# Two transformer blocks on one core: 512-column gate products with halves added by VectorE, and inverse roots spread by transposes

## Chip, cores and metric

The kernel runs on one core of one Trainium2 chip. The metric is the device time of one launch in microseconds; less is better. Products are made on TensorE (PE) into PSUM banks of 512 columns; VectorE (DVE), ScalarE (ACT) and GpSimd (POOL) work beside it, and SyncE (SP) issues nearly all transfers.

## The reference

x is 256 tokens by 1024, everything is float32. Two blocks follow each other:

```
xn = rmsnorm(x, mix_norm)
h = xn @ w_in                                  # 1024 x 6216
ya = rg_lru(conv4(lru_x)) * gelu(lru_gate) @ w_lru_br
yb = top-64 sparse attention (8 heads, 2 kv heads, index scores) @ w_attn_br
x = x + (sigmoid(gate_a) * ya + sigmoid(gate_b) * yb) @ w_out
x = x + (gelu(conv3(rmsnorm(x) @ w_up[:, :3072])) * (rmsnorm(x) @ w_up[:, 3072:])) @ w_down
x = x + sigmoid(rmsnorm(x) @ w_ple_gate) * (p @ w_ple_proj)

x = x + 0.5 * swiglu(rmsnorm(x))               # 1024 -> 2 x 2816 -> 1024
u = rmsnorm(x, mix_norm_2); proj = u @ w_mix_in_2   # 1024 x 5120
y_a = banded attention (8 heads); y_b = differential attention (4 heads) * norm
g_a, g_b = split(sigmoid(proj[gates] + b_gate_2))
x = x + (g_a * (y_a @ w_branch_a) + g_b * (y_b @ w_branch_b)) @ w_o
x = rmsnorm(x + 0.5 * swiglu(rmsnorm(x)))
```

## The kernel before

**Precision and units.** A float32 product is made of three rounded (fp32r) ones: high x high, weight high x input low, weight low x input high. A weight passes in units of 128 x 2048 (8 row tiles of 128, 256 output columns); a ring of three slots holds the raw weight, its rounded part `wh` and its residual `wl`. For each unit SP loads it (L393), ACT rounds it (`round_unit`, L567), DVE makes the residual (`rest_unit`, L1213), PE multiplies. Each engine's order is written out by hand; semaphores count units. Loads of slot u wait for the residual of unit u-3, roundings for the product of unit u-3 (down projections use half slots, six deep). The activations, transposed (1024 features in 8 tiles of 128 x 256 tokens), stand beside their residuals in `parts`, so that high and low are 512 consecutive columns.

**Two forms of product.** `half_pair` (L1854), `three` (L1795 to 1797) and `tokens` (L1915 to 1917) issue three products of 256 columns for each row tile and half of a unit; both halves share one bank, in a ring of three banks (`bank`), and one reader takes the finished bank. `both_halves` (L1820, L1825) issues one product of 512 columns (weight high x [high, low]) and one of 256 (weight low x high) for each, into a bank for each half; ACT then copies the low columns (L925 in the up projections) and DVE adds them to the main ones (L1606). The down projections do the same within one bank (L2310, L2313).

**Order.** First mixer: index keys KI, QI0, QI1 (units 0 to 2, on the unscaled x times the gain), K, V, four Q, LRU inputs and gates, RI, GA, GB; branches YB and YA (units 27 to 34, L1795 by `hidden_pair`); WO. Then the up projection UP1 with convolution (24 units, 39 to 62), DN1 (63 to 86), the per-layer embedding PR and PG, UP2 and DN2. Second mixer: units QA to GB' (138 to 157, called e = 0 to 19), the last eight of them (e = 12 to 19) the gates; attention of the two kinds is put between units by the table MIX2; branches BA, BB, then WO2, UP3, DN3, the last norm and four stores.

**Norms.** The sum of squares goes through ACT's square root; DVE takes the reciprocal and writes a diagonal matrix (`norm_diag`, L1225 and L1227), and PE multiplies a matrix of ones by it in full float32 (`spread_inv`, L1993), so that each partition has the 256 inverse roots; ACT copies them (L595). Keys (`head_diag`, `key_spread`, L2007) and the second mixer's eight heads (`ob_spread`, L2400) do this with 512 columns.

**Queues that the change touches.** ACT, start: mix gain by DMA (L624), sums of squares of x (L614), scaled copies of x (L621), unit 0 rounded, one half (by column) of unit 1, more squares, the other half, square root (L638), unit 2. ACT, later: the small functions Exp and Ln of the LRU's and the attention's parameters (L665 to L672) stand ahead of the rounding of unit 5. DVE: `choose(0)` (L1372 to L1379) stands ahead of the residual of unit 8. DVE in UP1, iteration r: add halves (L1606), scale (L1618), product r-1 (L1645), two taps (L1635), residual of unit r+3:

```
add_halves(r, i)
if with_conv:
    scale_unit(r, i)
if r or not isinstance(i, int):
    product(r - 1, i)
if with_conv:
    other_taps(r, i)
...
rest_unit(U[name] + r + 3, i)
```

ACT in UP1: copy the low halves (L925), activation r-1 (L940), rounding of unit r+3 (L567), first tap (L947). POOL splits each product into high and low (L1151, L1153). The third piece of DN1's first column waits for each of these splits in turn.

## Time and profile before

| | |
|---|---|
| median of 3 runs | 1054.02 us (1053.19 to 1055.79) |
| the profiled execution | 1054.05 us |
| its span, first to last instruction | 1052.2 us, 18502 instructions |
| granted TensorE clock, mean | 0.999 |
| busy: PE, DVE, ACT, POOL | 99%, 73%, 55%, 17% |
| HBM | 177 GB/s over the span |

The sum of durations on PE says little, as products overlap in their records: a 256-column product has a record of 0.28 us and the next starts 0.12 us later. Distances between starts are what a sequence takes. A row of a timeline merges neighbours of one line; the number in brackets is the engine's idle time before it and what ended it.

### The profile page before, as it was taken

Reading aid. Unit: us, or ns where it says so; the run is one execution under the profiler, and the core shown is the slowest. Engines: PE = TensorE matmul, PEld = TensorE weight load, DVE = VectorE, ACT = ScalarE, POOL = GpSimd, SP = SyncE. Lnnn points to the kernel's source line nnn. Section 1 sums busy time; section 2 is a strip of 40 time slices with the busy share of each in tenths; the row PEclk is TensorE's granted clock in tenths of the full one; section 3 lists DMA queues with packets and bytes.
Section 4 is the critical chain, followed back from the end, with each engine's and each line's share of the span. In section 5 each row is a group of like instructions: output and inputs, shape, how many; then the busy total and the mean of one; then the engine's idle time right before and its main releaser. Section 6 shows DMA issues by size and latency. Waiting matters only on the chain.

```text
span 1052.2 us, 18502 instructions
## 1 busy us (share of the span) xinstructions
PE 1041.7 (99%) x7126; PEld 961.1 (91%) x7126; DVE 771.0 (73%) x947; ACT 580.2 (55%) x808; POOL 183.4 (17%) x209
## 2 busy tenths in 40 slices
PE   9999999999999999999999999999999999999998
PEld 7899999999888888899888888999999998888887
DVE  5799875658899996558878866575665688878653
ACT  5835799445665555367544454446565455454442
POOL 0300001222312121012222220010000222222210
PEclk9999999999999999999999999999999999999999
DMA  8745366755667667466776476654434557665761
GB/s 252 224 142 163 121 194 197 246 165 160 182 178 195 172 183 208 123 208 190 203 196 194 141 212 173 209 192 160 161 122 163 158 159 201 194 180 143 215 186 40
DMA packets 289747, 186.97 MB, mean 178 GB/s; under 512 B 6703, under 2 KB 286326, under 8 KB 289686
## 3 DMA queue, kind: packets, MB, share of 16 engines
q1 hardware_dynamic: 289566, 186.02, 60.0%
q8 instruction: 44, 0.72, 0.3%
q14 instruction: 17, 0.14, 0.0%
q10 hardware_dynamic: 120, 0.09, 0.0%
HBM read 184.94 MB, written 1.08 MB: 177 GB/s over the span
## 4 chain that ended last, share of the span: by engine, by line
PE 80%; DVE 11%; issue 3%; ACT 3%; DMA 1%; SPq 1%; DVEq 0%; ACTq 0%
PE psum L1854 20%; PE psum L1820 16%; PE psum L2310 10%; PE psum L1825 9%; DVE wl L1213 5%; PE psum L2313 5%; PE psum L1795 4%; PE psum L1796 4%; PE psum L1797 4%; DVE logit L1635 1%; DVE page_x L1606 1%; DMA raw<-in_w_in 1%; ACT logit L947 1%; DVE page_x L1618 1%; PE psum L1802 1%
## 5 line engine op out<-in xcount | busy, mean ns | idle before, releaser
L1213 DVE TENSOR_TENSOR wl<-raw,wh 128x2048 fp32r<-128x2048 f32 (+3 forms) x210 | 415.5, 1996 | 103.1 <-ACT wh L567 102.8
L567 ACT ACTIVATE wh<-raw 128x2048 fp32r<-128x2048 f32 (+3 forms) x211 | 329.9, 1583 | 47.9 <-PE psum L1797 36.1
L1820 PE MATMUL psum<-parts,wh 128*128 128x512 f32 x1114 | 267.6, 391 | 0.0
L1854 PE MATMUL psum<-parts,wh 128*128 128x256 f32 x1376 | 251.1, 286 | 1.6 <-DVE wl L1213 0.9
L1820 PEld LDWEIGHTS psum<-parts,wh 128*128 128x128 f32 x1114 | 204.5, 188 | 39.9 <-DVE wl L1213 0.5
L1854 PEld LDWEIGHTS psum<-parts,wh 128*128 128x128 f32 x1376 | 213.8, 192 | 5.0 <-issue 2.5
L1854 PE MATMUL psum<-parts,wl 128*128 128x256 f32 x688 | 192.0, 283 | 0.0
L1825 PEld LDWEIGHTS psum<-parts,wl 128*128 128x128 f32 x1114 | 143.7, 191 | 6.0
L1825 PE MATMUL psum<-parts,wl 128*128 128x256 f32 x1114 | 145.5, 283 | 0.0
L1854 PEld LDWEIGHTS psum<-parts,wl 128*128 128x128 f32 x688 | 130.9, 192 | 0.0
L2310 PE MATMUL psum<-parts,wh 128*128 128x512 f32 x476 | 120.3, 393 | 1.5 <-DVE wl L1213 1.5
L925 ACT ACTIVATE page_q<-psum 128x512 f32<-128x512 f32 x68 | 40.4, 594 | 124.7 <-PE psum L1825 124.5
L2310 PEld LDWEIGHTS psum<-parts,wh 128*128 128x128 f32 x476 | 85.4, 189 | 17.4 <-DVE wl L1213 1.9
L1795 PE MATMUL psum<-parts,wh 128*128 128x256 f32 x324 | 92.8, 287 | 0.1
L1797 PE MATMUL psum<-parts,wl 128*128 128x256 f32 x324 | 91.7, 283 | 0.0
L1796 PE MATMUL psum<-parts,wh 128*128 128x256 f32 x324 | 91.7, 283 | 0.0
L1151 POOL CAST parts<-page_g 128x256 f32 x68 | 39.8, 585 | 290.7 <-DVE page_g L1645 290.7
L1606 DVE TENSOR_TENSOR page_x<-psum,page_q 128x512 f32<-128x512 f32 x68 | 46.7, 687 | 36.2 <-ACT page_q L925 36.2
L2313 PEld LDWEIGHTS psum<-parts,wl 128*128 128x128 f32 x476 | 65.4, 190 | 4.9
L2313 PE MATMUL psum<-parts,wl 128*128 128x256 f32 x476 | 66.9, 282 | 0.0
L1153 POOL TENSOR_TENSOR parts<-page_g,parts 128x256 f32 x68 | 62.1, 913 | 12.0 <-POOL parts L1151 11.8
L1795 PEld LDWEIGHTS psum<-parts,wh 128*128 128x128 f32 x324 | 62.1, 192 | 0.6 <-issue 0.5
(253 smaller groups left out, 1128.4 us busy)
## 6 DMA issues: line engine op xcount, KB each, us to landing
raw<-in_ffn_w_in SPq DMA_DIRECT2D x88, 512.0 KB
raw<-in_w_in SPq DMA_DIRECT2D x24, 1024.0 KB
raw<-in_w_up SPq DMA_DIRECT2D x48, 512.0 KB
raw<-in_w_mix_in SPq DMA_DIRECT2D x20, 1024.0 KB
raw<-in_ffn_w_out SPq DMA_DIRECT2D x32, 448.0 KB
raw<-in_w_down SPq DMA_DIRECT2D x24, 512.0 KB
raw<-in_ffn_w_out SPq DMA_DIRECT2D x16, 512.0 KB
raw<-in_w_attn_br SPq DMA_DIRECT2D x4, 1024.0 KB
```

What stands on the lines that cost most here:

```text
L567: act.activation(place(wh, u), place(raw, u), ACT.Copy).then_inc(rounded, 1)
L1153: pool.tensor_tensor(low, src, high.bitcast(F32), ALU.subtract).then_inc(lo_done, 1)
L1213: dve.tensor_tensor(place(wl, u), place(raw, u), place(wh, u).bitcast(F32), ALU.subtract).then_inc(rest, 1)
L1606: dve.tensor_tensor(page_x[:, 2 * j:2 * j + 2, :], main_part(RING_BASE[j]), page_q[:, 2 * j:2 * j + 2, :], ALU.add).then_inc(read_d, 1)
L1795: mm(ps, w, high, start=first, stop=False)
L1796: mm(ps, w, low, start=False, stop=False)
L1797: return mm(ps, wl[:, slot, w0:w0 + P], high, start=False, stop=last)
L1820: mm(banks[base + s], wh[:, u % RING, w:w + P], both[:, t0 + k, :, :].rearrange("p h t -> p (h t)"), start=(k == 0), stop=False)
L1825: ins = mm(banks[base + s][:, 0:T], wl[:, u % RING, w:w + P], both[:, t0 + k, 0, :], start=False, stop=(k == K - 1))
L1854: ins = mm(bank(group(u))[:, s * T:(s + 1) * T], w, (low if j == 1 else high)[:, t0 + k, :], start=(k == 0 and j == 0), stop=(k == K - 1 a ...
L2310: mm(ps, wh[:, u % RING, w0 + k * P:w0 + k * P + P], hidden[:, k0 + k, :, :].rearrange("p h t -> p (h t)"), start=(k0 + k == 0), stop=False)
L2313: ins = mm(ps[:, 0:T], wl[:, u % RING, w0 + k * P:w0 + k * P + P], hidden[:, k0 + k, 0, :], start=False, stop=(k0 + k == sum(pieces) - 1))
```

## The change

It has these parts; the rest of the diff renames semaphores and views.

1. **Gates of the second mixer** (e = 12 to 19): `gate_unit` makes each half of a unit in a bank of its own, from the ring of three banks: eight products of 512 columns, then eight of 256. ACT copies the low columns to `pT` or `kt1`, DVE adds, and ACT takes the tanh of the sum one unit later (`gate_tanh`), in place of straight out of the bank. Three roles of the banks' waits follow from it.
2. **Branches of the first mixer**: seven of eight units by `both_halves` over pairs of banks (3,4), (5,6), (1,2); ACT copies the low parts to `logit`, DVE adds, then gates. The last unit stays in three products.
3. **Spreads**: DVE takes only the reciprocal; PE transposes `rms[:, i]`, read 128 times, with the identity: two transposes for a norm, four for the keys, eight for the heads, in place of products with a diagonal.
4. **Start**: the token half i = 1 of x is issued by ACT (two transfers) and not by SP; QI0's weight comes in two transfers, by row tiles 0 to 3 and 4 to 7, and is rounded and multiplied in these parts; the squares of x come after these roundings; the first spread stands one step later; five warming products and not four.
5. **Small functions** (Exp, Ln) stand behind the rounding of unit 8 and no longer ahead of that of unit 5.
6. **Residual of unit 8** ahead of `choose(0)`.
7. **UP1**: in the last two iterations (r = 22 and 23) the residual comes first, ahead of the addition of halves.
8. **Stores**: the second halves of the output are issued by ACT.

```diff
+            def gate_tanh(e):
+                h = 2 * (e - 12)
+                act.wait_ge(half_added, h + 2)
+                act.activation(gate_tile(h), gate_tile(h), ACT.Tanh, bias=param("b_gate_2", h), scale=0.5)
+                act.activation(gate_tile(h + 1), gate_tile(h + 1), ACT.Tanh, ...).then_inc(read_a, 1)
...
+                    if e > 12:
+                        gate_tanh(e - 1)
+                    for s in range(2):
+                        h = 2 * (e - 12) + s
...
+                        act.activation(gate_low(h), gate_bank(h)[:, T:2 * T], ACT.Copy).then_inc(half_low, 1)
...
+                if e >= 12:
+                    for h in (2 * (e - 12), 2 * (e - 12) + 1):
+                        dve.wait_ge(half_low, h + 1)
+                        dve.tensor_tensor(gate_tile(h), gate_bank(h)[:, 0:T], gate_low(h), ALU.add).then_inc(half_added, 1)
...
+            def gate_unit(e):
+                u = U["QA"] + e
+                unit_ready(u)
+                for s in range(2):
+                    h = 2 * (e - 12) + s
+                    if h < 3:
+                        pe.wait_ge(read_a, READ_BY["A"][group(U["QA"]) + 9 + h + 1])
+                    else:
+                        pe.wait_ge(half_added, h - 2)
+                    for k in range(K):
+                        mm(gate_bank(h), wh[...], hx[:, 16 + k, :, :].rearrange("p h t -> p (h t)"), start=(k == 0), stop=False)
+                    for k in range(K):
+                        ins = mm(gate_bank(h)[:, 0:T], wl[...], hx[:, 16 + k, 0, :], start=False, stop=(k == K - 1))
+                    ins.then_inc((half_done, mm_done)[s], 1)
...
+            def gated_sum(n, page):
+                m, g = n % 4, group(U["YB"]) + n
+                both = logit[:, n % 4, :]
+                dve.wait_ge(branch_low, n + 1)
+                dve.tensor_tensor(both..., main_part(BRANCH_BASE[n]), both..., ALU.add).then_inc(read_d, 1)
+                dve.wait_ge(read_d, READ_BY["D"][g + 1])
+                dve.scalar_tensor_tensor(out=part, in0=part, scalar=1.0, in1=both, op0=ALU.add, op1=ALU.mult).then_inc(branch_done, 1)
...
-                diag = root[:, 0:T].rearrange("p (i t) -> p i t", i=2)
-                dve.tensor_tensor(diag, ident..., rms..., ALU.mult).then_inc(diag_done, 1)
+                dve.reciprocal(rms[:, :], rms[:, :]).then_inc(inv_ready, 1)
...
-                pe.wait_ge(diag_done, n + 1)
-                mm(stat_bank[:, 0:T], ones[:, 0:P], root[:, 0:T], start=True, stop=True).then_inc(inv_done, 1)
+                pe.wait_ge(inv_ready, n + 1)
+                for i in range(2):
+                    ins = pe.transpose(stat_bank[:, i * P:(i + 1) * P], rms[:, i:i + 1].to_broadcast([P, P]), ident[:, :])
+                ins.then_inc(inv_done, 1)
...
             find_top(0, range(8))
+            rest_unit(8)
             choose(0)
-            rest_unit(8)
...
+                    rest_first = with_conv and r >= n_hidden - 2
+                    if rest_first:
+                        rest_unit(U[name] + r + 3, i)
                     add_halves(r, i)
...
-                    rest_unit(U[name] + r + 3, i)
+                    if not rest_first:
+                        rest_unit(U[name] + r + 3, i)
...
             gained_high(4, 4)
-            round_half(1, 0, early_round)
+            act.wait_ge(early_loaded, 16)
+            act.activation(early_part(wh, 0), early_part(raw, 0), ACT.Copy).then_inc(early_round, 1)
+            act.wait_ge(loaded[0][1], LOADED)
+            act.activation(early_part(wh, 1), early_part(raw, 1), ACT.Copy).then_inc(rounded, 1)
+            square_tokens(0)
             square_tokens(1)
-            round_half(1, 1, rounded)
```

## Rows read from the trace of the kernel before

**Rows 1.** The page, part 1: busy time, share and instructions of each engine.

```profile
PE 1041.7 (99%) x7126; PEld 961.1 (91%) x7126; DVE 771.0 (73%) x947; ACT 580.2 (55%) x808; POOL 183.4 (17%) x209
```

**Rows 2.** Windows of the branches, L1795 alone: stretch, us, PE, PEld, clock, DMA.

```profile
184.61:230.69 46.08, 36.22 (x128) 24.46 (x128) 1.00 0.64 208
```

**Rows 3.** The same of L1820 in the second up projection's steady part.

```profile
529.46:596.26 66.80, 45.80 (x192) 35.28 (x193) 1.00 0.65 181
```

**Rows 4.** The same of L2310 in the first down projection, sixteen pieces.

```profile
402.49:447.15 44.66, 32.05 (x128) 22.99 (x129) 1.00 0.60 168
```

**Rows 5.** Timeline of DVE at the mixer's unit 13 (start, us, instruction, wait).

```profile
767.54 2.29 DVE L1213 TENSOR_TENSOR wl<-raw,wh 128x2048 fp32r<-128x2048 f32 x1 [0.19 <-ACT wh L567]
```

**Rows 6.** Timeline of PE around one spread, and around the heads' spread.

```profile
681.34 0.60 PE L1993 MATMUL psum<-root,ones 128*128 128x256 f32 x2
...
682.01 0.28 PE L1854 MATMUL psum<-parts,wl 128*128 128x256 f32 x1
...
819.41 1.88 PE L2400 MATMUL psum<-page_y,ones 128*128 128x512 f32 x4
...
821.25 0.28 PE L1796 MATMUL psum<-parts,wh 128*128 128x256 f32 x1
```

**Rows 7.** Timeline of PE, transposes at the start and of the attention's tiles.

```profile
5.03 1.63 PE L2036 MATMUL psum<-ident,page_x 128*128 128x128 f32 x8
...
758.83 1.04 PE L2140 MATMUL psum<-ident,logit 128*128 128x128 f32 x8
```

**Rows 8.** Timelines of DVE and PE where the second branch starts.

```profile
822.39 1.36 DVE L1454 TENSOR_TENSOR parts<-page_q,parts 128x512 fp32r<-128x512 f32 x3
...
824.00 0.28 PE L1795 MATMUL psum<-parts,wh 128*128 128x256 f32 x1
```

**Rows 9.** Timelines of DVE and PE around the stop at 64.7.

```profile
61.19 0.29 DVE L1372 TENSOR_SCALAR page_y<-page_y,top 128x128 f32<-128x128 f32 x1
...
65.73 0.50 PE L1854 MATMUL psum<-parts,wh 128*128 128x256 f32 x2 [0.93 <-DVE wl L1213]
```

**Rows 10.** Timelines of PE and ACT around the stop at 41, and later.

```profile
41.36 0.83 PE L2001 MATMUL psum<-ones,logit 128*128 128x1 f32 x6 [0.31 <-ACT logit L747]
...
38.89 1.90 ACT L567 ACTIVATE wh<-raw 128x2048 fp32r<-128x2048 f32 x1
...
57.40 0.60 ACT L681 ACTIVATE logit<-psum 128x512 f32<-128x512 f32 x1 [3.91 <-PE psum L1854]
```

**Rows 11.** Timelines of four engines at UP1's end; windows of L2310.

```profile
387.50 0.68 DVE L1606 TENSOR_TENSOR page_x<-psum,page_q 128x512 f32<-128x512 f32 x1
...
391.97 0.68 DVE L1606 TENSOR_TENSOR page_x<-psum,page_q 128x512 f32<-128x512 f32 x1
...
394.72 1.79 DVE L1213 TENSOR_TENSOR wl<-raw,wh 128x1024 fp32r<-128x1024 f32 x1
396.43 0.41 DVE L1645 TENSOR_TENSOR page_g<-page_x 128x256 f32<-128x256 f32 x1
...
390.69 1.05 ACT L567 ACTIVATE wh<-raw 128x1024 fp32r<-128x1024 f32 x1
...
397.02 0.40 POOL L1151 CAST parts<-page_g 128x256 f32 x1 [1.59 <-DVE page_g L1645]
...
396.57 2.33 PE L2310 MATMUL psum<-parts,wh 128*128 128x512 f32 x8 [1.39 <-DVE wl L1213]
...
389.00:399.69 10.69, 6.47 (x24) 4.28 (x25) 1.00 0.80 210
```

**Rows 12.** Timelines of ACT, DVE and PE where unit 2 begins.

```profile
14.61 1.90 ACT L567 ACTIVATE wh<-raw 128x2048 fp32r<-128x2048 f32 x1
...
16.55 2.29 DVE L1213 TENSOR_TENSOR wl<-raw,wh 128x2048 fp32r<-128x2048 f32 x1
...
19.61 0.40 PE L1854 MATMUL psum<-parts,wh 128*128 128x256 f32 x2
```

**Rows 13.** Windows at the stores: five engines, clock, DMA share, GB/s.

```profile
1048.75:1051.25 2.50, 0.00 (x0) 0.00 (x0) 0.00 (x0) 0.00 (x0) 0.00 (x0) 0.88 1.03 385
```

More of the change, by code:

```diff
@@ L594, in copy_inv @@
                 act.wait_ge(inv_done, n + 1)
-                act.activation(root[:, T:2 * T], stat_bank[:, 0:T], ACT.Copy).then_inc(inv_copied, 1)
+                act.activation(root[:, :], stat_bank[:, 0:T], ACT.Copy).then_inc(inv_copied, 1)
             def norm_high(n):
@@ L601, in norm_high @@
                     act.activation(high[:, t0 + k, :], squares[:, k, :], ACT.Copy).then_inc(xh_done, 1)
-            def round_half(u, s, signal):
-                act.wait_ge(loaded[0][u], LOADED)
-                part = [t[:, u, :].rearrange("p (k n) -> p k n", n=256)[:, :, s * P:(s + 1) * P] for t in (wh, raw)]
-                act.activation(part[0], part[1], ACT.Copy).then_inc(signal, 1)
             def square_tokens(h):
@@ L874, in _ @@
             y_high(1)
-            for u in range(U["YB"], U["WO"]):
-                round_unit(u + 2)
+            for n in range(8):
+                round_unit(U["YB"] + n + 2)
+                if n < 7:
+                    group_done(group(U["YB"]) + n)
+                    if n >= 4:
+                        act.wait_ge(branch_done, n - 3)
+                    act.activation(logit[:, n % 4, :].rearrange("p (a t) -> p a t", a=2), low_part(BRANCH_BASE[n]),
+                                   ACT.Copy).then_inc(branch_low, 1)
             def merged_high(n, page):
@@ L1087, in _ @@
                 act.activation(xtok[:, 0, h * 512:(h + 1) * 512], fin_banks[2 * h][:, :], ACT.Copy, scale=rms[:, 0:1]).then_inc(fin_copied, 1)
+            o = out[0].rearrange("(i p) d -> p i d", p=P)
+            for i in range(2):
+                act.wait_ge((fin_copied, fin_copied_d)[i], 2)
+                act.dma_start(o[:, i, 512:1024], xtok[:, i, 512:1024]).then_inc(stored, 16)
         @block.gpsimd
@@ L1388, in _ @@
             add_scores(3)
-            head_diag(0, root[:, :])
+            head_inverse(0)
             rest_unit(7)
@@ L1845, in unit_ready, with half_pair @@
                 pe.wait_ge(rest, u + 1 + 3 * i3)
-            def half_pair(u, s, passes=(0, 1, 2), before=None, high=xh, low=xl, t0=0, final=2):
-                for k in range(K):
+            def half_pair(u, s, passes=(0, 1, 2), before=None, high=xh, low=xl, t0=0, final=2, ks=range(K)):
+                for k in ks:
                     if before:
@@ L2004, in key_spread @@
             def key_spread():
-                pe.wait_ge(hdiag, 1)
-                mm(stat_bank[:, :], ones[:, 0:P], root[:, :], start=True, stop=True).then_inc(hinv, 1)
+                pe.wait_ge(head_ready, 1)
+                for j in range(4):
+                    ins = pe.transpose(stat_bank[:, j * P:(j + 1) * P], hrms[:, j:j + 1].to_broadcast([P, P]), ident[:, :])
+                ins.then_inc(hinv, 1)
             def qk_stat(n):
@@ L2397, in ob_spread @@
             def ob_spread():
-                pe.wait_ge(hdiag, 2)
-                for n, bank in ((5, stat_bank), (6, turn_bank)):
-                    mm(bank[:, :], ones[:, 0:P], ob_diag[:, (n - 5) * 512:(n - 4) * 512], start=True, stop=True).then_inc(hinv, 1)
+                pe.wait_ge(head_ready, 2)
+                for n, bank in ((0, stat_bank), (4, turn_bank)):
+                    for j in range(4):
+                        ins = pe.transpose(bank[:, j * P:(j + 1) * P], hrms[:, n + j:n + j + 1].to_broadcast([P, P]), ident[:, :])
+                    ins.then_inc(hinv, 1)
             branch(U["BA"], 0, ob_stat)
```

186 lines of the change are left out of this document (114 added, 72 removed).

## The prediction

> **What bounds the kernel.** I read the page first: TensorE (PE) is busy 99% of a span of 1052.2 us, VectorE (DVE) 73%, ScalarE (ACT) 55% [rows 1]. So a change is worth what it takes out of PE's own stream, or what it takes out of the few places where PE stops. The profiled execution took 1054.05 us, 1.85 over its span; the median of the runs is 1054.02, so a sum against either is the same.
>
> Since products overlap in their records, I count PE by the distance between starts, not by durations. A unit in three 256-column products for each (row tile, half) takes 46.08 / 8 = 5.76 us, 0.120 for a product [rows 2]. A unit with one 512-column and one 256-column product over two alternating banks takes 66.80 / 12 = 5.57 [rows 3]. With a tile's products one after the other in a single bank, as in the down projections, 16 pieces of 8 pairs take 44.66, so 0.349 for a pair and 5.59 for 16 pairs [rows 4]. The columns are 768 either way; what is saved is a product's fixed part.
>
> Then the waits: PE waits visibly in only a handful of places, which I take below with the queue of the engine that it waits for.
>
> **Branches of the first mixer.** Seven of eight units go from 5.76 to 5.57: 7 x 0.19 = 1.3, say -1.4 with the eighth's shorter surroundings left at nothing. The new work is one ACT copy of 512 columns and one DVE add (about 0.7) for each unit; before, a unit held about 1.9 of ACT and 3.0 to 3.7 of DVE in 5.76, so both fit. They are behind PE by less than a unit and banks are three pairs deep. Without that cover each unit would cost some 1.3 more.
>
> **Gates of the second mixer.** Eight units of 16 pairs in single banks: 8 x (5.76 - 5.59) = -1.4. The ring is now of half units: half h may start when half h-3 was copied by ACT and added by DVE. I walked the queues from unit to unit. DVE's next residual runs from 767.54 for 2.29 [rows 5], the two adds of unit 13 (0.42 each) come behind it, the first of them done at about 770.1; PE wants that bank for the second half of unit 14, at about 770.4. That is 0.3 to spare, the tightest; later ones have 0.4 to 0.9. ACT's tanhs run a unit later, before the copies (0.8 for two). I cost this at nothing, with 0 to 1.5 as bounds. ACT's copy of turned tiles comes 0.4 earlier, which helps the attention.
>
> **Roots spread by transposes.** Before, a spread is a product of full precision: from its start at 681.34 two ordinary 256-column products (0.12 each) later PE is at 682.01, so it costs 0.67 - 0.24 = 0.43. The two 512-column ones cost 821.25 - 819.41 - 0.12 = 1.72, 0.86 each [rows 6]. Eight transposes in a row, two tiles of the attention, occupy 1.04 us, about 0.12 each, with a first one of 0.2 [rows 7]. The new transposes have the same form; only their weights are one column read 128 times, which no row shows. Two cost 0.24 to 0.33, four 0.48, eight 0.97. That is -0.15 at each of five places (-0.7; the sixth is in the start), -0.4 for the keys, and 0.75 less on PE for the second attention's output. Bounds: 0.11 for each (-0.2 at a place) and the 0.2 of cold ones at the start, 1.63 us for eight [rows 7], where nothing is saved. The removed diagonals are DVE time off the path: PE was not waiting for them, as the spread stands behind other products.
> The Trainium skill, "TensorE: Matmul & The Clock Gate", Part 4, PE-mode transpose, speaks against this: it gives about 275 ns for a 128x128 transpose inside a kernel, mostly access latency. By that figure the five pairs cost 0.6 and the keys 0.2 more than the products they replace, instead of 1.1 less. The row of eight back-to-back transposes is nearer to this code, since a latency that is paid once is hidden in a row of them.
>
> Of the 0.75 little is kept. The branch that follows starts at 824.00, and the last of the three splits that it needs ends at 822.39 + 1.36 = 823.75 [rows 8]; that chain hangs on a residual whose rounding PE released earlier, not on the spread. So the next wait is met after 0.2: -0.2.
>
> **The stop at 64.7.** PE waits 0.93 for a residual, 1.1 with the restart; DVE has spent 61.19 to 63.4 on the choice of keys first [rows 9]. The residual now goes ahead (its rounding ended at 53.5), and the next one then comes 1.2 before PE. The choice is needed only at 90. -1.1.
>
> **The stop at 41.** PE waits 0.31 for the square of the keys, 0.5 with the record's edges. ACT's rounding ahead of it starts at 38.89, after 3.4 us of small functions with two table loads [rows 10]. These move to behind a rounding that ends at about 53.5, where ACT idles 3.91 before 57.40 [rows 10]; they take that idle time nearly whole, and one more table load of 1.28 comes with the next root, while the one at 44.8 goes. If the cover were gone, up to 1.3 would show. -0.5.
>
> **The end of the up projection with convolution.** This is where I expect the opposite of what a first look says. PE waits 1.39 at 396.57 for residual 65 [rows 11], 0.15 at 392.1 for 64, and small amounts for split tiles: together 10.69 - 3 x 2.79 = 2.3 over the first three pieces, 389.00 to 399.69 [rows 11]. The change moves these two residuals ahead of the addition of their iteration. But DVE is the bound of this stage (5.71 for an iteration against 5.57), and the last product needs POOL's split too. New order: residual 64 at 387.50, 1.2 us (1.79 in the row, beside POOL), addition 22 at 388.7. Its work lasts 394.72 - 391.97 = 2.75, to 391.45. Only then can ACT activate and round weight 65: in the trace 0.43 behind the taps (they end at 391.97 less a residual's 1.71, so 390.26, and the rounding starts at 390.69), so 391.9 to 392.95. DVE idles 1.5 us there, then residual 65 to 394.2, addition 23 to 396.95, activation, product at 397.45, POOL's cast 0.18 behind its end (396.84 to 397.02 in the row), 398.05. From the cast's start to the end of PE's third piece the trace has 399.69 - 397.02 = 2.67: 400.7. That is 1.0 later than 399.69; with 1.79 for each residual 2.0 later. I take +1.1. The other end is that all 2.3 goes.
>
> **The start.** Half of x and half of the first query weight arrive on their own; ACT postpones the squares. But all of this ends in the residual of unit 2. Before: ACT rounds it 14.61 to 16.5, DVE 16.55 to 18.85, PE takes it up at 19.61 [rows 12]. In the new order ACT has the same list ahead of that rounding (two squares of 1.25, eight scaled copies, three roundings) and the sum of squares waits for it: it comes at about 15.1, DVE ends at 19.35. PE would be there at 18.2 and waits. -0.2, with -1.0 (transfers and ACT's waits shrink by all that PE gains) and +0.5 (the fifth warming product, 0.43, pushes the first transposes) as bounds. SP's queue is two issues shorter and one longer.
>
> **The stores.** Four transfers on two queues instead of one. In 1048.75 to 1051.25 the DMA engines are 1.03 busy at 385 GB/s [rows 13], so issue isn't what holds them: 0 (bounds -0.4, +0.3).
>
> **Sum**: -1.4 -1.4 -0.7 -0.4 -0.2 -1.1 -0.5 +1.1 -0.2 = -4.8. 1054.05 - 4.8 = 1049.2.
>
> **Rivals.**
> The two moved residuals do what they are for: for it speaks the wait of 1.39 that is put down to that residual alone; against it the two queues above. Then -2.3 in place of +1.1: 1045.8. Chance 0.17.
> Transposes with a repeated column go at 0.2 each: the five pairs and the keys give nothing, 1.1 less gain, 1050.3. By the Trainium skill's 275 ns of the same section, about 1051.1. Chance 0.10.
> A new stop beside these (branches, the start, the halves' ring at its bound of 1.5): some 1.8 back, 1051. Chance 0.13.
> Slower: the ring of half units becomes the bound of the gates. The place is each half's wait for its add; the price is that the copy stands behind a rounding and two tanhs on ACT (1.9 + 0.8) and the add behind a residual (2.29), against 2.79 for a half. If they came in the worst order PE would lose about 1 us in each of 13 halves: -4.8 + 13 = +8, 1062. It decides once adds come over 0.3 later than I have them, and beats the gain at 0.4 a half. Against it: the queues walked above, and 14 us of slack of residuals in this stage. Chance 0.05.
> That the change doesn't do what it says: the forms of the products are plain in it; 0.
> My forecast holds the other 0.55.
>
> **Numbers.** About 0.3%, 3.2 us, is what a measurement of this kernel can tell from no change, so faster is below 1050.9. The forecast (0.55, nearly all of it), the first rival (0.17) and half of the second lie there: 0.77. Within 0.3%: 0.17. Slower: 0.06. The range has the forecast's bounds and the first rival at its lower end, the restored stops at its upper: 1045.5 to 1051.8.
>
> **What the new profile would show.** Seven branch units at 5.57 and gates at 5.6 to 5.7 a unit; no wait of PE at 41 and 64; two transposes with under 0.35 between their neighbours; in the up projection's last iterations an idle stretch of DVE of about 1.5 us ahead of residual 65, and PE's third down piece ending about 1 us later relative to the stage's end. A wait of PE at the second branch's start below 0.6. I am wrong if that idle stretch is absent, if waits for the added halves appear, or if the gates' pitch in one bank isn't 0.349 a pair.

## The result, and the profile after

The changed kernel takes 1051.8 us against 1053.9 for the kernel before on the same chips: the ratio is 0.9978, 95% interval 0.9971 to 0.9985, a gain of 2.3 us (2.1 between the medians). The interval leaves out 1, but the gain is below the 0.3% from which the prediction counts a change as faster. 4.8 were forecast.

The span went from 1052.2 to 1050.2 us. The page's first part, as in [rows 1]:

```profile
PE 1037.2 (99%) x6894; PEld 948.7 (90%) x6894; DVE 776.7 (74%) x962; ACT 588.9 (56%) x831; POOL 183.8 (18%) x209
```

It shows nothing of the cause. I laid PE's starts in the two traces side by side, product by product, and noted how far the changed kernel is ahead at each place:

| place (time of after) | ahead by | of it new here | forecast |
|---|---|---|---|
| unit 2, 19.63 | 0.0 | 0.0 | 0.2 |
| scores, 41.87 | 0.54 | stop at 41 gone: 0.54 | 0.5 |
| unit 5, 44.08 | -0.60 | **new stop: -1.14** | 0 |
| unit 8, 64.80 | 0.93 | keys' spread 0.45, stop at 64.7: 1.06 | 0.4, 1.1 |
| end of branches, 228.40 | 2.29 | 1.35 | 1.4 |
| DN1 starts, 386.89 | 2.11 | **new stop at 231: -0.38**; spread 0.2 | 0.15 |
| fifth piece of DN1, 402.57 | -0.08 | **-2.19** | -1.1 |
| gates start, 752.42 | 0.55 | three spreads: 0.63 | 0.45 |
| gates end, 807.12 | 1.79 | 1.24 | 1.4 |
| end | 2.05 | heads' spread 0.1, one spread 0.2 | 0.35 |

Of it the products gave what was forecast, within 0.2, and the spreads a little more. The windows of the seven branch units, 5.57 each, beside 5.76 in [rows 2] (columns: stretch, us, PE, PEld, clock, DMA share, GB/s); then PE in unit 8, which follows the stop at 64.7, around a spread, in the first unit of the gates, and around the heads' spread:

```profile
183.67:222.64 38.97, 26.72 (x112) 20.48 (x112) 1.00 0.66 218
```

```profile
63.99 0.95 PE L2072 MATMUL psum<-ones,logit 128*128 128x1 f32 x8
64.80 0.48 PE L1922 MATMUL psum<-parts,wh 128*128 128x256 f32 x2
...
681.01 0.38 PE L2063 MATMUL psum<-ident,rms 128*128 128x128 f32 x2
681.15 0.48 PE L1922 MATMUL psum<-parts,wh 128*128 128x256 f32 x2
681.47 0.28 PE L1922 MATMUL psum<-parts,wl 128*128 128x256 f32 x1
...
752.42 2.14 PE L2443 MATMUL psum<-parts,wh 128*128 128x512 f32 x8
...
758.13 1.04 PE L2215 MATMUL psum<-ident,logit 128*128 128x128 f32 x8
...
817.61 1.03 PE L2501 MATMUL psum<-ident,hrms 128*128 128x128 f32 x8
...
822.01 0.39 PE L1861 MATMUL psum<-parts,wh 128*128 128x256 f32 x1 [0.49 <-DVE parts L1495]
```

Unit 8 no longer carries the wait of [rows 9]. From the spread's start to the third product are 0.46 us, less 0.24 for two products: two transposes cost 0.22, where the product of [rows 6] cost 0.43. A unit of the gates takes 5.71 from its first product to the next work (752.42 to 758.13); in the kernel before the same distance was 5.86 (752.97 to 758.83, [rows 7]). The heads' eight take about 0.9 instead of 1.7, and PE then waits 0.49 for the second branch's input, so that little is kept, as forecast from [rows 8].

**The stop at the first norm.** DVE, ACT, POOL and PE of after. The long rows of POOL are single splits of one tile:

```profile
38.85 2.88 DVE L1260 TENSOR_TENSOR wl<-raw,wh 128x2048 fp32r<-128x2048 f32 x1 [0.49 <-ACT wh L591]
...
27.78 1.91 ACT L591 ACTIVATE wh<-raw 128x2048 fp32r<-128x2048 f32 x1 [7.28 <-DMA raw<-in_w_in]
...
36.91 1.90 ACT L591 ACTIVATE wh<-raw 128x2048 fp32r<-128x2048 f32 x1
...
34.32 8.68 POOL L1152 TENSOR_TENSOR parts<-page_y,parts 128x256 fp32r<-128x256 f32 x5 [32.41 <-ACT parts L625]
...
39.53 2.78 POOL L1152 TENSOR_TENSOR parts<-page_y,parts 128x256 fp32r<-128x256 f32 x1
...
42.27 0.73 POOL L1152 TENSOR_TENSOR parts<-page_y,parts 128x256 fp32r<-128x256 f32 x1
...
42.63 0.38 PE L2189 MATMUL psum<-vals 64*128 64x256 f32 x1
44.08 0.48 PE L1922 MATMUL psum<-parts,wh 128*128 128x256 f32 x2 [1.07 <-issue]
```

In the kernel before, POOL's five splits take less and start earlier:

```profile
32.83 6.63 POOL L1105 TENSOR_TENSOR parts<-page_y,parts 128x256 fp32r<-128x256 f32 x5 [30.91 <-ACT parts L601]
```

ACT rounds unit 5 at 36.91, right behind the norm, as the small functions are gone from there ([rows 10]: 38.89). So DVE's residual of unit 5 falls into POOL's splits. The fourth of these, begun at 39.53, lasts 2.78 instead of 0.73 and ends 0.6 after the residual does at 41.72; the residual in turn takes 2.88 instead of 2.29. The Trainium skill, "SBUF — State Buffer", section "SBUF: two separate sides", says that VectorE with two operands in SBUF and GpSimd take one pair of ports by an exclusive lock, for the whole instruction; these rows agree: the fourth split ends 0.58 after the residual, where one alone takes 0.73, and the residual, which starts beside the third split (38.83 to 39.57, inside the long row), lasts 0.59 longer than alone. Then the fifth split follows, and PE goes on 1.09 us after its end.

**The end of the up projection.** The rows that answer to [rows 11], of DVE, ACT, POOL and PE:

```profile
383.61 2.94 DVE L1260 TENSOR_TENSOR wl<-raw,wh 128x1024 fp32r<-128x1024 f32 x2
386.47 0.68 DVE L1664 TENSOR_TENSOR page_x<-psum,page_q 128x512 f32<-128x512 f32 x1
...
390.73 1.23 DVE L1260 TENSOR_TENSOR wl<-raw,wh 128x1024 fp32r<-128x1024 f32 x1 [1.43 <-ACT wh L591]
391.87 0.68 DVE L1664 TENSOR_TENSOR page_x<-psum,page_q 128x512 f32<-128x512 f32 x1
...
389.65 1.04 ACT L591 ACTIVATE wh<-raw 128x1024 fp32r<-128x1024 f32 x1
...
394.61 0.72 POOL L1200 TENSOR_TENSOR parts<-page_g,parts 128x256 f32 x1 [0.18 <-POOL parts L1198]
395.79 0.40 POOL L1198 CAST parts<-page_g 128x256 f32 x1 [0.46 <-DVE page_g L1703]
...
395.38 0.50 PE L2391 MATMUL psum<-parts,wh 128*128 128x512 f32 x1 [1.36 <-POOL parts L1200]
397.15 0.79 PE L2391 MATMUL psum<-parts,wh 128*128 128x512 f32 x1 [1.26 <-POOL parts L1200]
397.74 1.91 PE L2394 MATMUL psum<-parts,wl 128*128 128x256 f32 x8
399.45 2.34 PE L2391 MATMUL psum<-parts,wh 128*128 128x512 f32 x8
```

Two residuals in a row, an idle stretch of DVE of 1.43 ahead of residual 65, and the last cast 8.90 after the down projection's start, against 8.02 before: this is the walk of the prediction. What it didn't have stands in PE's rows: PE stops twice, for each of the last two splits, and the eight products from 397.74 take 1.71 instead of 0.95. The windows of after (stretch, us, PE, PEld, DVE, ACT, POOL, clock, DMA share, GB/s):

```profile
393.00:396.00 3.00, 1.52 (x6) 0.69 (x4) 2.32 (x7) 1.85 (x3) 1.49 (x3) 1.00 0.63 182
396.00:397.50 1.50, 0.35 (x1) 0.35 (x2) 0.53 (x2) 1.49 (x3) 0.91 (x2) 0.74 0.00 1
397.50:398.50 1.00, 1.00 (x5) 0.90 (x5) 0.85 (x1) 1.00 (x3) 0.00 (x0) 0.50 0.00 0
398.50:400.00 1.50, 1.50 (x8) 1.40 (x7) 1.50 (x3) 1.01 (x2) 0.00 (x0) 0.50 0.02 5
```

The granted clock is 0.50, the 1.2 GHz level, after two stops, and is back at the full one (2.4 GHz) after 400.

### The profile page after: what moved, and what is told of

Same layout as the page of the kernel before. It is cut to its first block, busy times and chain, and to the rows that moved or that the text cites. A ratio compares the mean times of both kernels' runs of the same rounds, so it can differ in the third digit from the quotient of the medians.

```text
span 1050.2 us, 18083 instructions
## 1 busy us (share of the span) xinstructions
PE 1037.2 (99%) x6894; PEld 948.7 (90%) x6894; DVE 776.7 (74%) x962; ACT 588.9 (56%) x831; POOL 183.8 (18%) x209
## 3 DMA queue, kind: packets, MB, share of 16 engines
q10 hardware_dynamic: 696, 1.14, 0.3%
## 4 chain that ended last, share of the span: by engine, by line
PE 83%; DVE 10%; ACT 3%; issue 3%; DVEq 0%; DMA 0%; ACTq 0%; POOL 0%; POOLq 0%
PE psum L1886 19%; PE psum L1922 18%; PE psum L2391 10%; PE psum L1891 10%; PE psum L2394 5%; DVE wl L1260 5%; PE psum L2443 3%; PE psum L1861 2%; PE psum L1863 2%; PE psum L1862 2%; DVE logit L1693 2%; PE psum L2446 1%; DVE page_x L1664 1%; ACT logit L979 1%; DVE page_x L1676 1%
## 5 line engine op out<-in xcount | busy, mean ns | idle before, releaser
L1886 PE MATMUL psum<-parts,wh 128*128 128x512 f32 x1226 | 294.1, 391 | 0.0
L1886 PEld LDWEIGHTS psum<-parts,wh 128*128 128x128 f32 x1226 | 224.9, 188 | 43.8 <-DVE wl L1260 0.5
L1922 PE MATMUL psum<-parts,wh 128*128 128x256 f32 x1120 | 203.3, 285 | 1.9 <-issue 1.1
L1922 PEld LDWEIGHTS psum<-parts,wh 128*128 128x128 f32 x1120 | 173.9, 192 | 3.6 <-issue 2.1
L1891 PEld LDWEIGHTS psum<-parts,wl 128*128 128x128 f32 x1226 | 158.0, 191 | 6.5
L1891 PE MATMUL psum<-parts,wl 128*128 128x256 f32 x1226 | 160.0, 283 | 0.0
L1922 PE MATMUL psum<-parts,wl 128*128 128x256 f32 x560 | 156.0, 283 | 0.0
L2391 PE MATMUL psum<-parts,wh 128*128 128x512 f32 x476 | 121.0, 394 | 2.6 <-POOL parts L1200 2.6
L957 ACT ACTIVATE page_q<-psum 128x512 f32<-128x512 f32 x68 | 40.4, 594 | 125.2 <-PE psum L1891 125.0
L1922 PEld LDWEIGHTS psum<-parts,wl 128*128 128x128 f32 x560 | 106.4, 192 | 0.0
L2391 PEld LDWEIGHTS psum<-parts,wh 128*128 128x128 f32 x476 | 85.9, 190 | 18.4 <-POOL parts L1200 3.4
L2394 PEld LDWEIGHTS psum<-parts,wl 128*128 128x128 f32 x476 | 66.3, 193 | 4.9
L2394 PE MATMUL psum<-parts,wl 128*128 128x256 f32 x476 | 67.7, 285 | 0.0
L1861 PE MATMUL psum<-parts,wh 128*128 128x256 f32 x212 | 60.9, 287 | 0.6 <-DVE parts L1495 0.5
L1862 PE MATMUL psum<-parts,wh 128*128 128x256 f32 x212 | 60.0, 283 | 0.0
L1863 PE MATMUL psum<-parts,wl 128*128 128x256 f32 x212 | 60.0, 283 | 0.0
L1013 ACT ACTIVATE page_y<-x 128x256 f32<-128x256 f32 x24 | 9.9, 412 | 70.1 <-DVE x L1750 61.8
```

Of the source, the lines that this page charges most:

```text
L1861: mm(ps, w, high, start=first, stop=False)
L1862: mm(ps, w, low, start=False, stop=False)
L1863: return mm(ps, wl[:, slot, w0:w0 + P], high, start=False, stop=last)
L1886: mm(banks[base + s], wh[:, u % RING, w:w + P], both[:, t0 + k, :, :].rearrange("p h t -> p (h t)"), start=(k == 0), stop=False)
L1891: ins = mm(banks[base + s][:, 0:T], wl[:, u % RING, w:w + P], both[:, t0 + k, 0, :], start=False, stop=(k == K - 1))
L1922: ins = mm(bank(group(u))[:, s * T:(s + 1) * T], w, (low if j == 1 else high)[:, t0 + k, :], start=(k == 0 and j == 0), stop=(k == K - 1 a ...
```

## The experiments

All are compared with the kernel before on their own chip. Medians differ by about 1 us from chip to chip, so the ratios count; their intervals are 1.0 to 1.4 us to either side, and a difference under 1 us between two versions is read from their traces.

| version | median us | ratio to before | interval |
|---|---|---|---|
| e1_rest_behind | 1048.99 | 0.9945 | 0.9932 to 0.9957 |
| e2_functions_back | 1051.89 | 0.9979 | 0.9970 to 0.9988 |
| e3_pool_four | 1051.24 | 0.9967 | 0.9955 to 0.9980 |
| e4_old_start | 1050.71 | 0.9960 | 0.9947 to 0.9972 |
| f1_only_65 | 1050.04 | 0.9959 | 0.9946 to 0.9972 |
| f2_clock_kept | 1050.26 | 0.9966 | 0.9954 to 0.9978 |
| f3_both | 1048.11 | 0.9939 | 0.9926 to 0.9952 |
| f4_merged_early | 1047.98 | 0.9939 | 0.9927 to 0.9951 |
| g1_x_two_queues | 1048.63 | 0.9948 | 0.9934 to 0.9961 |
| g2_weight_halves | 1048.33 | 0.9944 | 0.9931 to 0.9958 |
| g3_choose_first | 1048.53 | 0.9948 | 0.9935 to 0.9962 |
| g4_spread_twice | 1050.60 | 0.9964 | 0.9950 to 0.9977 |
| h1_one_wait | 1051.43 | 0.9967 | 0.9955 to 0.9980 |
| h2_one_wait_best | 1047.33 | 0.9931 | 0.9917 to 0.9944 |
| h3_old_pairs | 1050.61 | 0.9963 | 0.9949 to 0.9977 |

### Residuals 64 and 65

```diff
-                    rest_first = with_conv and r >= n_hidden - 2
+                    rest_first = False
```

> The changed kernel, but in the convolving up projection residuals 64 and 65 go behind the addition of their iteration again, as in the kernel before. Theory: moved ahead, they delayed the additions, and with them POOL's last splits; the stop of PE in the third down piece (2.6 us in two waits, and then products at the pitch of the lower clock) is theirs. So the third down piece ends 10.7 us after the stage's start again, not 12.6 to 12.9, the granted clock stays at 1.00 there, and the time is 2.2 us below the changed kernel, about 1049.6. Rival: the residuals ahead are what they should be and the delay comes from a stage that begins 2.1 us earlier against its transfers: then PE stops for 1.39 us for residual 65 as well as for the splits, and the time is 1052 or more.

PE and the windows of this version:

```profile
395.59 1.91 PE L2391 MATMUL psum<-parts,wh 128*128 128x512 f32 x7 [0.83 <-DVE wl L1260]
397.95 0.51 PE L2391 MATMUL psum<-parts,wh 128*128 128x512 f32 x1 [0.45 <-POOL parts L1200]
```

```profile
388.59:399.25 10.66, 9.21 (x50) 7.41 (x49) 10.36 (x16) 7.51 (x11) 4.81 (x6) 1.00 0.82 215
```

The three pieces take 10.66 against 12.56, at full clock. PE waits for residual 65 again and still is done 1.9 earlier: the moved residuals removed one wait and made a longer one. In time the version is 3.5 below the changed kernel by the ratios, which agrees with 2.2 within their intervals. Its profiled execution shows something else as well: behind the same stop of 1.1 us at 43 the clock fell to 0.50 for 3 us here, and not in after:

```profile
44.60:47.60 3.00, 3.00 (x17) 3.00 (x16) 2.79 (x6) 2.79 (x7) 1.16 (x1) 0.50 0.72 251
```

From the pair behind that stop to the start of the down projection this execution takes 1.5 us longer than after (344.32 against 342.81). A stop of this length thus costs 1.5 more in one execution, and nothing in another.

Next, `r >= n_hidden - 1`, so that only residual 65 is ahead:

> The changed kernel, but only residual 65 goes ahead of its addition, residual 64 stays behind. Theory: what POOL splits last decides the third down piece. Residual 64 behind its addition takes the first of the two delays away: the split of hidden tile 22 comes as early as with both behind. Residual 65 ahead still delays addition 23, so the last split ends 0.9 to 1.2 later than with both behind, 8.6 to 8.9 after that tile's stage... counted from the start of the down projection 10.2 to 10.5 us, and the third piece ends 11.6 to 12.0 after that start if the clock holds (12.5 if it falls), against 10.66 with both behind. About 1050.0. Rival: residual 65 alone takes its own wait of PE away (1.0 us) and costs nothing: then the third piece ends at 10.0 or less and the time is below the version with both behind.

The three pieces with what PE waits ahead of the fourth take 11.24, below the 11.6 to 12.0 expected and 0.6 over both behind. Part of the theory fell: the last split ends 9.31 after the start, exactly as in e1_rest_behind, where the split before it took 1.82 instead of 0.74 beside DVE's residual. The activation of the last tile is 1.1 later, though, and so is ACT's rounding of unit 66 behind it, for which PE waits 0.58 ahead of the fourth piece: all of the 0.6. The rival, 10.0 or less, fell too.

### The clock

```diff
+                                    if name == "DN1" and k >= 6:
+                                        for _ in range(6):
+                                            mm(stat_bank[:, T:2 * T], wh[...], wh[...], start=True, stop=True)
                                     pe.wait_ge(lo_done, lows + k0 + k + 1)
```

> The changed kernel with six products of 256 columns more, into a bank that nobody reads, ahead of each of the waits for the last two split tiles in the third piece of the first down projection (0.72 us each, inside waits of 1.5 us). They add nothing to the result. Theory: of the 12.56 us of the first three pieces 1.0 is the fall of the granted clock to the 1.2 GHz level after two stops in a row, 0.33 more follows in the fourth piece. With PE busy half of each stop the granted clock stays at 1.00, the third piece ends 1.3 us after the last split instead of 2.3, and the time is 1.0 to 1.3 below the changed kernel in executions where that one falls, 1050.6. Rival: the clock falls for another reason, or the slow products are slowed by something else (weights late, a port): then the third piece ends 2.3 after the last split as before, and the time is unchanged.

PE and the windows of the first three pieces and the fourth:

```profile
395.47 0.50 PE L2395 MATMUL psum<-parts,wh 128*128 128x512 f32 x1 [0.72 <-POOL parts L1200]
395.80 0.88 PE L2392 MATMUL psum<-wh 128*128 128x256 f32 x6
397.23 0.50 PE L2395 MATMUL psum<-parts,wh 128*128 128x512 f32 x1 [0.56 <-POOL parts L1200]
397.57 1.11 PE L2398 MATMUL psum<-parts,wl 128*128 128x256 f32 x8
399.10 2.06 PE L2395 MATMUL psum<-parts,wh 128*128 128x512 f32 x8 [0.42 <-DVE wl L1260]
```

```profile
386.90:399.10 12.20, 10.51 (x62) 8.90 (x61) 8.86 (x18) 7.31 (x11) 3.70 (x6) 1.00 0.74 187
399.10:401.96 2.86, 2.86 (x17) 2.54 (x17) 2.83 (x4) 0.49 (x1) 0.00 (x0) 1.00 0.55 167
```

The clock stays at 1.00 and the eight products take 0.95 again. But the fourth piece now meets residual 66, later for the same reason as in f1_only_65, and waits 0.58; the lower clock had hidden that. So of the 2.2 lost here the clock is 0.6 (12.56 + 3.12 - 12.20 - 2.86), half of what I had put down to it, and 1.5 is the rest (12.20 - 10.69): 0.9 for the later splits and 0.6 for residual 66.

That the added products change nothing else is seen in e3_pool_four, which has the code of after in this stage and whose clock didn't fall behind the same two stops (1.41 and 1.27). Its windows of the three pieces and the fourth are those of f2_clock_kept:

```profile
386.47:398.65 12.18, 9.09 (x50) 7.29 (x49) 8.84 (x18) 7.31 (x11) 3.71 (x6) 1.00 0.76 192
398.65:401.53 2.88, 2.88 (x17) 2.54 (x18) 2.85 (x4) 0.49 (x1) 0.00 (x0) 1.00 0.64 177
```

In the four other executions with this code (after, e2_functions_back, e4_old_start, h1_one_wait) the clock fell there, and the fourth piece ends 15.69 to 16.57 after the stage's start against 15.05: the fall costs 0.6 to 1.5.

### The stop at the first norm

> The changed kernel, but ScalarE's small functions with their two table loads stand behind the first norm again. Theory: in the changed kernel the residual of unit 5 came forward into POOL's splits of the first norm and stretched them (8.68 us for five against 6.63). With the functions back POOL takes about 6.6 us again and ends at 41.0, and what PE waits for is the square of the keys and the residual of unit 5, both 1.5 us later than in the kernel before, as the norm itself is: its first pair of unit 5 starts at 44.8 to 45.0 instead of 44.08, so +0.8, about 1052.6. Rival: POOL's time has nothing to do with the residual beside it: it stays at 8.7 us and ends at 43.

POOL takes 6.63 again and ends at 40.4: the collision theory holds. The pair starts at 44.43, 0.4 over the changed kernel and 0.4 less than expected, as all of this execution is 0.5 earlier; PE stops 1.8 at 40.4, for the square of the keys. In time it equals the changed kernel (ratios 0.9979 and 0.9978), so taking the move back alone gains nothing.

```diff
-POOL_LOWS = {0: 5, 2: 3, 4: 5}
-LATE_BEFORE = {0: 0, 2: 3, 4: 8}
+POOL_LOWS = {0: 4, 2: 3, 4: 5}
+LATE_BEFORE = {0: 0, 2: 4, 4: 9}
```

> The changed kernel, but POOL splits four tiles of the first norm instead of five, and VectorE four instead of three. Theory: the stop of 1.19 us at 42.6 waits for POOL's fifth split alone; POOL's four end at about 41, VectorE's residual of unit 5 comes 0.4 later, at about 42, ahead of PE. The stop goes, the pair of unit 5 starts at 42.9 to 43.0, and the time is 1.1 us below the changed kernel, 1050.7. Rival: the stop waits for the residual of unit 5 or the square of the keys: then it stays, 0.4 longer, 1052.2.

Half wrong. Four splits take POOL 8.30 us, nearly as long as five (8.68). Two of them are the long ones, the first beside DVE's scalings (4.19, was 3.86) and the third beside its residual (2.77); what is saved is a short one of 0.7, and DVE's longer list takes back 0.3 of that. POOL ends at 42.82, the pair starts at 43.65, 0.43 earlier.

The old start (all of x and the whole weight by SP, squares and halves as before):

> The changed kernel with the start of the kernel before: all of x and the whole first query weight by SyncE's queue, squares in their old places, halves by columns, four warming products. Theory: the new start gains nothing at the residual of unit 2 (19.6 either way) and puts SyncE's loads of units 4 and 5 off by 0.5 to 1.5 us, which makes the first norm 1.5 us late. With the old start the norm comes at 31.8, POOL's splits end at about 41.4 even when stretched, the stop at 42.6 goes, and the time is 1.1 to 1.2 us below the changed kernel, 1050.6. Rival: the load is late for another reason; then the norm still comes at 33.3 and the time stays at 1051.8 or rises by 0.2.

POOL and PE:

```profile
32.89 8.68 POOL L1151 TENSOR_TENSOR parts<-page_y,parts 128x256 fp32r<-128x256 f32 x5 [30.98 <-ACT parts L623]
42.57 0.50 PE L1920 MATMUL psum<-parts,wh 128*128 128x256 f32 x2
```

The norm is at 31.9 and POOL's splits, still 8.68 long, end at 41.6. No stop is left, and the pair starts at 42.57, 1.5 earlier than in after. So the stop needs the late norm (1.5 us). That it needs the collision too (2.0 us of POOL) is worked out and not run: with splits of 6.63 from 34.32 on POOL would be done at 40.95, 2 us ahead of PE. The late norm goes back to the load of unit 4, which lands late. The two parts of the new start, apart:

> f3_both with one part of the new start: one half of x by ScalarE's queue, all else as in the old start. What is open: in five of six profiled executions with the new start the load of unit 4 lands 7.3 to 7.7 us after its issue and the first norm is 1.5 us late, in none of four with the old one. Theory A: the second queue at the start is what disturbs SyncE's queue; then unit 4 is rounded at 27.2 to 28.0 instead of 26.3 to 26.7, PE stops for about 1.2 us at 42, and the time is about 1.0 above f3_both, 1049.1. Theory B: it is the weight in two loads; then unit 4 is rounded at 26.3 to 26.7 here and the time is 1048.1 or 0.1 to 0.3 less.

> f3_both with the other part of the new start: the first query weight in two loads, the squares behind its rounding, x by SyncE's queue alone. Theory A (the second queue disturbs): unit 4 is rounded at 26.3 to 26.8, no stop at 42, 1048.1 to 1048.4. Theory B (the weight in two loads, one issue more on SyncE's queue, disturbs): unit 4 is rounded at 27.2 to 28.0, a stop of about 1.2 us at 42, 1049.1.

Unit 4 is rounded at 26.64 and 25.95, 6.0 and 6.5 us after its issue. Six of the seven profiled executions with both parts have 7.5 to 7.6; the seventh, f1_only_65, has 6.3, and no stop at 43. Of the executions with the old start one, h3_old_pairs, has 7.1, the others 6.3 to 6.7. So neither theory is borne out, but each part was profiled once, and one execution with both parts was early as well: what delays the load stays open. g1_x_two_queues has a stop of 0.6 at 42, since its load was issued 0.9 later than that of f3_both (20.61 against 19.74). In g2_weight_halves PE is 0.9 ahead of f3_both at 17.5 and waits 1.0 at 18.2 for the residual of unit 2, so that the new start's gain ends there, as forecast.

The last 1.09 us of the stop: PE's queue holds sixteen waits there, two for each tile, and six of them stand behind the one for POOL's last split.

```diff
-            for k in range(K):
-                pe.wait_ge(xh_done, HI["N0"] + k + 1)
-                low_ready(0, k)
+            pe.wait_ge(xh_done, HI["N0"] + K)
+            low_ready(0, K - 1)
+            low_ready(0, POOL_LOWS[0] - 1)
```

> The changed kernel with one wait of PE for each of three semaphores ahead of the pair of unit 5 (all eight rounded tiles, the last of VectorE's splits, the last of POOL's), in place of sixteen, two for each tile. Theory: PE takes waits one by one, and those that stand behind the one for POOL's last split cost it time after that split has ended: in all three executions with the stop the pair starts 1.06 to 1.09 us after POOL's end. With one wait last it starts 0.1 to 0.4 after it: the stop is 0.7 shorter, 1051.1. Rival: something else ends 1.06 us after POOL's split (the distance stays at 1.06), and the time is unchanged.

POOL's last split ends at 43.08 here and PE goes on at 43.29:

```profile
43.29 0.48 PE L1922 MATMUL psum<-parts,wh 128*128 128x256 f32 x2 [0.17 <-issue]
```

0.21 instead of 1.09: a row of waits that are already met costs PE time of its own, when it stands behind the late one. Where all sixteen were met early, in the kernel before, the pair starts 0.31 after the last score, which is the usual gap. The edit has fewer waits and the late one last; which of the two does it was not run apart. The pair starts 0.8 earlier; the ratio fell by 0.0011, 1.2 us, which the intervals alone would not show.

### Both edits, and the merging addition

> The changed kernel with the old start and with residuals 64 and 65 behind, two edits that were run one at a time. Theory: both stops are independent, so the gains add: 1.1 to 1.2 for the stop at 42.6 and 2.0 to 2.8 for the down projection, 1048.0 to 1048.6; the profile shows no stop of PE over 0.3 between 20 and 60 and a third down piece at 10.66 us. Rival: one hides the other (transfers that come earlier make residual 65 no earlier, the down projection loses what the start gained): 1049.0 to 1049.6, as with one of them.

They add: 1048.11, no stop between 20 and 60, and three pieces in 10.67. Against after the last product starts 3.8 earlier (1041.17 against 1044.93), 1.6 of it at the first norm and 2.2 in the first four down pieces. Against before the time is 6.4 us less. At 42 this version has no margin: h3_old_pairs and g4_spread_twice, which follow, have the same splits and a stop of 0.6 there, one as PE comes 0.5 earlier, the other as unit 4 comes 0.8 later.

The stop at 231. DVE's last merging addition, of after and then of the next version:

```profile
229.32 1.52 DVE L1622 TENSOR_TENSOR page_q<-page_q,page_x 128x512 f32<-128x512 f32 x1
```

```profile
228.11 0.69 DVE L1623 TENSOR_TENSOR page_q<-page_q,page_x 128x512 f32<-128x512 f32 x1
```

```diff
             for n in range(8):
                 round_unit(U["YB"] + n + 2)
+                if n >= 5:
+                    merged_high(0, page_q, (n - 5,))
...
-            merged_high(0, page_q)
+            merged_high(0, page_q, (3,))
```

> The same version as f3_both, but ScalarE rounds the first three merged tiles of the first mixer each as soon as it is merged, between branch units, not after all branches, so that POOL splits them earlier. Theory: the stop of 0.38 us in the first output projection comes from VectorE's last merging addition, which takes 1.52 us instead of 0.78 beside POOL's splits (225.8 to 233.2). With three splits done before, that addition takes 0.7 to 0.8, the stop goes, and the time is 0.3 to 0.4 below f3_both. Rival: the splits beside VectorE's residuals of the branches delay those, a branch unit becomes longer, and nothing or less than nothing is gained.

With three of POOL's splits out of the way the addition takes 0.69, and the stop is gone (PE's row of products at 231 is whole). PE gains 0.4 there; the median, 0.1 less, can't show it, and this execution began 0.4 later at unit 2.

> f4_merged_early (old start, residuals 64 and 65 behind, merged tiles rounded early) with the same one wait for each semaphore. Theory: where POOL has finished before PE comes, the waits behind each other leave a gap of 0.39 between the last score and the pair, 0.1 over the usual one; the time is 0.1 to 0.3 less, 1047.7 to 1047.9, and in executions in which x comes late the stop is shorter by 0.7. Rival: no difference, 1048.0.

1047.33, ratio 0.9931: 7.3 us below the kernel before and 5 below the changed one, the best version of the study. The pair starts 0.31 after the last score, the usual gap. That it is 0.7 below f4_merged_early in the median is within the intervals.

### The terms of the sum

> f3_both with the branches of the first mixer and the gates of the second in three 256-column products again, as in the kernel before. Theory: the two terms are what a unit's pitch says: 1.35 for the branches (seven units at 5.76 against 5.57) and 1.25 for the gates; the stop of 0.38 in the first output projection goes, since POOL then starts earlier against it; together +2.2, 1050.3. Rival: the time does not follow the pitch, since waits later in the attention or in the output projections take up what a stage gives: then it is +1 or less, and the spans between stages show where.

The last product comes 2.3 later than in f3_both (1043.47 against 1041.17), and by the ratios the time is 2.5 longer; the stop at 231 is gone. So the two largest terms are worth in time what their pitch says, 2.6, less the 0.4 that the shorter branches cost in the output projection.

> f3_both with every spread of inverse roots done twice (the same transposes into the same places again, the heads' spread of the second attention left as it is): 2 transposes more at each of five places on PE's path, 4 more for the keys, 2 more in the start. Theory: a transpose of a repeated column goes at 0.11 to 0.12 in a row, so 14 cost 1.6, with the start's 1.6 to 1.9: 1049.7 to 1050.0. Rival: 0.2 each, 2.8 to 3.2: 1050.9 to 1051.3. By the 275 ns of the Trainium skill's page on TensorE, Matmul and The Clock Gate, Part 4, it would be 3.9 to 4.4, about 1052.2.

PE at the same spread as above, now four transposes: 0.67 to the third product, less 0.24.

```profile
679.20 0.60 PE L2061 MATMUL psum<-ident,rms 128*128 128x128 f32 x4
679.55 0.48 PE L1920 MATMUL psum<-parts,wh 128*128 128x256 f32 x2
679.87 0.28 PE L1920 MATMUL psum<-parts,wl 128*128 128x256 f32 x1
```

Two more transposes cost 0.21, and from 43 us on the fourteen extra ones add up to 1.6, 0.11 each. The time is 2.6 higher by the ratios; on the trace the rest, 0.8, is the start, and a stop of 0.6 at 42 where unit 4 was rounded 0.8 later than in f3_both. The 275 ns of the Trainium skill, "TensorE: Matmul & The Clock Gate", Part 4: PE-mode transpose, are a duration, measured on bf16. The record of one transpose here lasts 0.27 too, but what it adds to a row is 0.11.

> f3_both with the residual of unit 8 behind the choice of keys again, as in the kernel before. The prediction put all of the stop at 64.7 (1.1 us) down to this order. Theory: VectorE comes to this place 1.8 us earlier than in the kernel before, since the key scores and their root come earlier without the small functions ahead of them; with the choice first the residual ends at 63.6 to 63.7, PE is there at 63.2, so only 0.4 to 0.6 comes back: 1048.6. Rival: the order is all of it: 1.1 comes back, 1049.2.

0.5 comes back on PE, as expected: a stop of 0.36 at 63.5, 0.50 with the restart. The order is thus not all of the 1.1. In the kernel before, the choice of keys begins at 61.19; with the small functions out of the way and a norm that isn't late it begins at 58.95, and the old order would have cost only half.

## Why the prediction was wrong

**Sum and bounds.** Forecast -4.8, measured -2.3, on the trace -2.05, at the upper end of the range and within 0.3%. Of the 2.75 that are missing on the trace, 1.14 are the new stop at the first norm, 0.38 the new stop in the first output projection and 1.1 the end of the up projection. The number is near that of the third rival, a new stop beside these (1051); but the places that it named were the start, the branches and the ring of halves, and over a third of what is missing is a term of the sum itself.

**Right.** The branches (1.35 for 1.4), gates (1.24 for 1.4), spreads (0.22 for two transposes, under the 0.24 to 0.33 of the prediction), no wait for an added half, the stop at 41 (0.54 for 0.5), the heads' spread (0.1 for 0.2, since the next wait is met), unit 2 held by its residual (0.0 for 0.2). The stop at 64.7 went as forecast, 1.06, but not for one reason: the moved residual alone does it (e2_functions_back), and the moved functions with a norm in time would have done half of it (g3_choose_first).

**Wrong: the move of the small functions was costed only at the place that they go to.** "They take that idle time nearly whole" is so. But what stood behind them, a rounding and with it a residual, came forward by 2 us into POOL's splits, and POOL was stretched by 2. The prediction walked the waits of PE, and named the sharing of DVE and POOL only for the two residuals at the end of the up projection. With a norm that was 1.5 late, the last split became what PE waits for. The sum had nothing for this; the stop is 1.14, and 0.8 of it is the row of waits behind the late one (h1_one_wait). It is the price of this step and the next together: it is gone with the old start (e4_old_start), while with the functions back PE waits for the square of the keys in its place (e2_functions_back).

**Wrong: the start as a matter of unit 2 alone.** The step said "SP's queue is two issues shorter and one longer" and stopped at unit 2. The load of unit 4, issued by the same queue at 20.18, was issued 0.55 later and taken up 0.9 longer after its issue than before, so it was rounded 1.5 later, and with it came the first norm.

**Mis-sized: the end of the up projection**, +1.1 forecast, +2.2 measured. The walk over DVE, ACT and POOL is what the trace shows (idle stretch 1.43 for 1.5, last cast at 8.90 for 9.05 after the stage's start), and it costs 0.9 at full clock. What the sum put at nothing is behind it: the activation of the last tile comes 2.0 later (7.85 after the stage's start against 5.83), with it the rounding of weight 66, and at full clock PE waits 0.6 for that residual (f2_clock_kept, e3_pool_four); and the split before the last is 2 us later as well, so that PE stops twice in a row, behind which the clock fell, 0.6 in this execution.

**Missed: the first output projection**, 0.4. The shorter branches were costed with "both fit"; but what follows them, four splits of POOL started in one lump, then lies beside the addition on which the output projection waits.

## What to carry to other kernels

When work is moved away from a queue, follow what moves up behind it to the engine that it shares something with, and cost the collision there, not only the place that the work goes to. Where a stage ends in a chain over three engines, an order that gives one weight earlier can cost every tile of the chain; try it with the chain's last two members written down. Put the wait that comes last at the end of a row of waits, and merge the others.

## Not expected of the hardware

A split of POOL that takes 0.73 alone took 2.78 beside one residual of DVE, and an addition of DVE that takes 0.69 took 1.52 beside a split. Six waits behind the late one, though already met, cost PE about 0.9 us (1.09 against 0.21). The clock fell to its lower level behind stops of PE of 1.1 to 1.4 us in some executions and stayed at the full level behind the same stops in others (at 43 it fell in e1_rest_behind and not in after; in the down projection it fell in after and not in e3_pool_four).
